# Turning attention's operands by VectorE blocks and transfers in place of TensorE transposes, in a two-layer hybrid trunk

**Profile.** How to read it: one execution, slowest core, us unless ns; L and a number is a source line. 1 busy time by engine, 2 the same in 40 slices (tenths; PEclk the granted TensorE clock), 3 DMA queues, 4 the chain that set the end, 5 groups by cost and what they waited for, 6 DMA issues and landing times.

```text
span 2828.2 us, 34002 instructions
## 1 busy us (share of the span) xinstructions
PE 2820.0 (100%) x13015; PEld 2315.2 (82%) x13015; DVE 1952.7 (69%) x2595; ACT 1512.0 (53%) x2115; POOL 275.3 (10%) x469
## 2 busy tenths in 40 slices
PE   9999999999999999999999999999999999999999
PEld 7788888888888888888887888888888888888887
DVE  6785555555666568889976755655556674788888
ACT  6454545555556556555654544455555555664544
POOL 2000110000112110211230001100001121100000
PEclk9999999999999999999999999999999999999999
DMA  8566666666666676777775666666666666766665
GB/s 245 175 200 180 180 187 188 183 184 180 190 181 181 195 230 198 222 242 229 232 223 177 196 177 186 186 184 183 184 185 186 179 187 193 224 204 227 230 218 176
DMA packets 295155, 559.04 MB, mean 198 GB/s; under 512 B 23672, under 2 KB 28416, under 8 KB 294992
## 3 DMA queue, kind: packets, MB, share of 16 engines
q1 hardware_dynamic: 272848, 525.40, 61.9%
q0 software_dynamic: 17456, 29.34, 3.4%
q10 hardware_dynamic: 4688, 2.13, 0.3%
HBM read 535.81 MB, written 8.39 MB: 192 GB/s over the span
## 4 chain that ended last, share of the span: by engine, by line
PE 98%; DVE 1%; DMA 1%; issue 0%; ACT 0%; SPq 0%; DVEq 0%
PE main L1512 77%; PE mixer L1512 20%; DMA w_raw<-in_w_out 0%; PE mixer L1542 0%; DVE w_lo L918 0%; PE mixer L1740 0%; DMA mix_Y<-in_x 0%; PE mixer L1697 0%; DVE mix_Y L914 0%; PE mixer L1724 0%; PE mixer L1687 0%; PE mixer L1760 0%; PE mixer L1725 0%; DVE w_lo L895 0%; ACT w_hi L547 0%
## 5 line engine op out<-in xcount | busy, mean ns | idle before, releaser
L1512 PE MATMUL main<-w_hi,act 128*128 128x512 f32 x6296 | 2027.9, 394 | 0.4 <-DVE w_lo L895 0.4
L1512 PEld LDWEIGHTS main<-w_hi,act 128*128 128x128 f32 x6296 | 1183.0, 188 | 252.9 <-issue 5.6
L1512 PE MATMUL main<-w_lo,act 128*128 128x512 f32 x3148 | 1226.8, 390 | 0.0
L895 DVE TENSOR_TENSOR w_lo<-w_raw,w_hi 128x1024 fp32r<-128x1024 f32 x672 | 812.4, 1225 | 560.5 <-ACT w_hi L547 558.0
L547 ACT ACTIVATE w_hi<-w_raw 128x1024 fp32r<-128x1024 f32 x672 | 695.1, 1055 | 377.6 <-DMA w_raw<-in_w_in 375.0
L1512 PEld LDWEIGHTS main<-w_lo,act 128*128 128x128 f32 x3148 | 592.1, 188 | 117.6
L688 ACT ACTIVATE w_hi<-w_raw 128x1024 fp32r<-128x1024 f32 x320 | 330.8, 1054 | 289.4 <-DVE w_raw L909 143.0
L918 DVE TENSOR_TENSOR w_lo<-w_raw,w_hi 128x1024 fp32r<-128x1024 f32 x320 | 378.1, 1219 | 43.5 <-ACT w_hi L688 39.6
L1512 PE MATMUL mixer<-w_hi,act 128*128 128x512 f32 x920 | 300.2, 389 | 1.7 <-DVE w_lo L918 1.7
L439 POOL DMA_DIRECT2D act_T<-blocks x304 | 174.8, 583 | 1146.0 <-DVE blocks L1215 1137.7
L1512 PEld LDWEIGHTS mixer<-w_hi,act 128*128 128x128 f32 x920 | 172.7, 188 | 38.8 <-DVE w_lo L918 2.9
(11 more groups left out here) (280 smaller groups left out, 1864.0 us busy)
## 6 DMA issues: line engine op xcount, KB each, us to landing
w_raw<-in_w_in SPq DMA_DIRECT2D x736, 512.0 KB, 3.6
w_raw<-in_w_out SPq DMA_DIRECT2D x256, 512.0 KB, 4.2
act_T<-blocks POOLq DMA_DIRECT2D x304, 32.0 KB, 3.4
out<-mix POOLq DMA_DIRECT2D x7, 1024.0 KB, 6.3
mix<-in_x POOLq DMA_DIRECT2D x4, 1024.0 KB, 7.3
mix<-out POOLq DMA_DIRECT2D x4, 1024.0 KB, 8.2
mix_Y<-in_x SPq DMA_DIRECT2D x7, 512.0 KB, 7.7
mix_Y<-blocks POOLq DMA_DIRECT2D x64, 32.0 KB, 3.2
```

Of the source, the lines that this page charges most:

```text
L895: dve.tensor_tensor(w_lo[:, n % RAW, :, :], w_raw[:, n % RAW, :, :], w_hi[:, n % HI, :, :].bitcast(F32), ALU.subtract).then_inc(w_lo_ready, 1)
L1512: return pe.matmul(out_, lhsT, rhs, start=start, stop=stop, skip_group_check=True)
```

**Timings so far.**

| | before |
|---|---|
| median time | 2827.49 us |
| profiled execution, span | 2828.2 us |
| TensorE busy | 2820.0 us (100%) |
| VectorE busy | 1952.7 us (69%) |
| ScalarE busy | 1512.0 us (53%) |
| GpSimd busy | 275.3 us (10%) |
| TensorE's share of the chain that ended last | 98% |
| w_lo (L895), mean of one | 1225 ns |
| w_hi (L547), mean of one | 1055 ns |
| from 1000 to 1410 us (the gate chunks of layer 0 end in it): VectorE busy | 352.20 us of 410 |
| block transpose of 128x1024 on VectorE (L1215) | 1245 ns |
| one move of a 32 KB block by GpSimd (L439) | 583 ns to issue |

**Reference program.**

```python
for layer in range(2):                                   # x: (1, 256, 4096) float32
    h = rms_norm(x, norm_w[layer])
    g_q,g_k,g_v,g_a,s_q,s_k,s_v,d_q,d_k,d_v,r_x,gate = split(h @ w_in[layer])
    y_gla  = gla_mixer(...)                              # gated linear attention
    # sliding window, 8 heads of 128, window 128:
    #   q = rms_norm(q) * q_norm; k = rms_norm(k) * k_norm
    #   p = exp(q k^T - slope*dist - m); o = p v / (sum p + exp(sink - m))
    y_swa  = swa_mixer(...)
    # differential, 8 heads, two maps of 64 channels each:
    #   q, k normed per map; p_c = softmax(q_c k_c^T - slope*dist)
    #   w = p_0 - lambda * p_1; o = rms_norm(w v)
    y_diff = diff_mixer(...)
    y_lru  = rglru_mixer(...)                            # recurrence over positions
    y = concat(y_gla, y_swa, y_diff, y_lru) * silu(gate) # 4 * 1024 columns
    x = x + y @ w_out[layer]                             # w_out: (4096, 4096)
```

**Modification.** The queries, keys and softmax weights of both attentions are turned on VectorE in 32x32 blocks (one instruction for each set) and placed by 16 small transfers a set. SyncE issues those of queries and keys from the same queue that issues the weights: for a sliding-window head before the weights of group 5, for differential heads before those of groups 2 and 9. GpSimd issues those of the softmax weights. The norm weights of queries are folded into those of keys. The last steps of a head hang at later groups. The first of the recurrence's gate chunks is turned the same way and multiplied in SBUF; the second stays with TensorE.

```diff
-    DIFF_PE = ({0: "turn", 1: "scores", 5: "wT", 6: "o"}, {7: "turn", 8: "scores", 12: "wT", 13: "o"})
-    DIFF_ACT = ({3: "turned", 6: "exp", 9: "out"}, {10: "turned", 12: "exp", 15: "out"})
-    DIFF_DVE = ({4: "scores", 6: "w", 7: "wT"}, {11: "scores", 12: "w", 14: "wT"})
+    DIFF_PE = ({1: "scores", 10: "o"}, {8: "scores", 17: "o"})
+    DIFF_ACT = ({3: "turned", 6: "exp", 13: "out"}, {10: "turned", 13: "exp", 19: "out"})
+    DIFF_DVE = ({4: "scores", 6: "w"}, {12: "scores", 13: "w"})
...
+            def move_blocks(src, dst, done):                       # on SyncE
+                out_ = dst.rearrange("p (k n) -> p k n", n=P)
+                in_ = src.rearrange("p (k n) -> p k n", n=P)
+                for a in range(4):
+                    for b in range(4):
+                        sp.dma_start(out_[b * 32:(b + 1) * 32, :, a * 32:(a + 1) * 32],
+                                     in_[a * 32:(a + 1) * 32, :, b * 32:(b + 1) * 32]).then_inc(done, 16)
+            def move_q(layer, i):
+                u = layer * 8 + i
+                sp.wait_ge(S["turned_q"], u + 1)
+                if u:
+                    sp.wait_ge(S["scores"], u)
+                move_blocks(s_qB, s_qT, S["moved_q"])
+            def move_qk(layer, head):
+                u = layer * 8 + head
+                sp.wait_ge(DF["turned_qk"], u + 1)
+                if u:
+                    sp.wait_ge(DF["scores"], u)
+                move_blocks(d_qkB, cut(1024, 512), DF["moved_qk"])
...
+                        if J_SWA <= j < J_SWA + 8 and g == 5:
+                            move_q(layer, j - J_SWA)
+                        if J_DIFF <= j < J_DIFF + 4 and g in (2, 9):
+                            move_qk(layer, (j - J_DIFF) * 2 + (g == 9))
                         if n >= 4:
                             weights(layer, j, g)
...
+            def move_p(layer, i):                                  # on GpSimd
+                u = layer * 8 + i
+                pool.wait_ge(S["turned_p"], u + 1)
...
+                move_blocks(s_pB.rearrange("p (k n) -> p k n", k=3), s_pT, S["moved_p"])
+            def move_w(layer, head):
...
+                pool.wait_ge(DF["turned_w"], u + 1)
...
+                move_blocks(d_wB.rearrange("p (k n) -> p k n", k=3), d_wT, DF["moved_w"])
...
                 if s == "turned":                                  # ScalarE, differential
-                    act.wait_ge(DF["turned"], u + 1)
-                    act.activation(d_qT, M[0][:, 0:256], ACT.Copy, scale=par[:, layer, Q_DQ:Q_DQ + 1])
-                    act.activation(d_kT, M[0][:, 256:512], ACT.Copy, scale=par[:, layer, Q_DK:Q_DK + 1]).then_inc(DF["qkT"], 1)
+                    act.wait_ge(DF["moved_qk"], (u + 1) * MOVES * 16)
...
+                    act.activation(d_kTs, d_kT, ACT.Copy, scale=par[:, layer, Q_DK:Q_DK + 1]).then_inc(DF["kT"], 1)
...
                     ins.then_inc(DF["qkn"], 1)                     # VectorE, "norm"
+                    dve.wait_ge(DF["qkn"], u + 1)
+                    dve.transpose(d_qkB, cut(512, 512)).then_inc(DF["turned_qk"], 1)
...
-            if g in (3, 5):
-                diff(layer, i * 2 + 1, "sq" if g == 3 else "norm")
+            if g in (4, 6):
+                diff(layer, i * 2 + 1, "sq" if g == 4 else "norm")
...
-                if g == 3:                                         # TensorE, sliding window
-                    pe.wait_ge(S["qn"], u + 1)
-                    for t in range(T):
-                        ins = pe.transpose(M[0][:, t * P:(t + 1) * P], s_qn[:, t * P:(t + 1) * P], ident[:, :])
-                    ins.then_inc(S["turned"], 1)
-                if g == 8:
-                    pe.wait_ge(S["p"], u + 1)
-                    for b in range(3):
-                        ins = pe.transpose(M[2][:, b * P:(b + 1) * P], s_p[:, b * P:(b + 1) * P], ident[:, :])
-                    ins.then_inc(S["pT"], 1)
...
-                if s == "turn":                                    # TensorE, differential
-                    pe.wait_ge(DF["qkn"], u + 1)
-                    for t in range(T):
-                        pe.transpose(M[0][:, t * P:(t + 1) * P], d_qn[:, t * P:(t + 1) * P], ident[:, :])
...
                 if s == "scores":
-                    pe.wait_ge(DF["qkT"], u + 1)
+                    pe.wait_ge(DF["kT"], u + 1)
...
-                if s == "wT":
-                    pe.wait_ge(DF["w"], u + 1)
-                    for b in range(3):
-                        ins = pe.transpose(M[3][:, b * P:(b + 1) * P], d_w[:, b * P:(b + 1) * P], ident[:, :])
-                    ins.then_inc(DF["wT"], 1)
...
-                        if j == J_GATE + 7 and g in (3, 6):
-                            turn_gated(layer, 6, g // 6, M[5])
```

More of the change, by code:

```diff
@@ L149, in hybrid_trunk @@
         s_qn, s_qT = cut(0, 256), cut(256, 256)
-        s_s, s_p, s_pT = cut(512, 384), cut(896, 384), cut(1280, 384)
+        s_s, s_p, s_pT = cut(512, 384), cut(896, 384), cut(3332, 384)
+        s_pB, s_qB = cut(2948, 384), cut(1920, 256)
         s_sm = small[:, 0:16]
@@ L163, in hybrid_trunk @@
         d_qT = cut(1024, 256)
-        d_kT = cut(1536, 256)
+        d_kT, d_kTs = cut(1280, 256), cut(1536, 256)
+        d_qkB = d_sq
         d_s = cut(1792, 768)
@@ L167, in hybrid_trunk @@
         d_w, d_wT = cut(3328, 384), cut(3712, 384)
+        d_wB = d_p[:, 0:384]
         d_osq = cut(4096, 256)
@@ L207, in hybrid_trunk @@
         S = {n: sem("swa_" + n) for n in
-             "sq ssq rstd qn turned qT scores s max neg p sink den rden pT pTc o y".split()}
+             "sq ssq rstd qn turned_q moved_q scores s max neg p sink den rden turned_p moved_p o y".split()}
         K = {n: sem("swak_" + n) for n in "ssq rstd kn turned kT".split()}
@@ L214, in hybrid_trunk @@
         DF = {n: sem("diff_" + n) for n in
-              "ssq sqk rstd qkn turned qkT scores s max neg p rp coef w0 w wT wTc o osq orstd y".split()}
+              "ssq sqk rstd qkn turned_qk moved_qk kT scores s max neg p rp coef w0 w turned_w moved_w o osq orstd y".split()}
         x_in = [sem(f"x_in{i}") for i in range(9)]
@@ L294, in hybrid_trunk @@
         MOVES = 16
-        BLOCK_SETS = 16
+        BLOCK_SETS = 17
         def rx_turned(layer, i):
@@ L305, in next_x_turned @@
         def next_x_turned(layer, n):
-            return layer * BLOCK_SETS + 8 + n + 1
+            return layer * BLOCK_SETS + 9 + n + 1
         def x_in_place(engine, layer, g):
@@ L333, in y_in_place @@
             elif g < 12:
-                engine.wait_ge(y_moved_last, (layer + 1) * MOVES * 16)
+                engine.wait_ge(y_moved_last, (2 * layer + 1) * MOVES * 16)
             else:
@@ L434, in move_blocks @@
             def move_blocks(src, dst, done):
-                out_ = dst.rearrange("p (k n) -> p k n", k=8)
+                out_ = dst.rearrange("p (k n) -> p k n", n=P)
                 for a in range(4):
@@ L452, in move_x @@
                 move_blocks(blocks if n < 7 else x_blocks, F[:, n * 1024:(n + 1) * 1024], x_moved if n < 7 else x_moved_last)
+            def move_p(layer, i):
+                u = layer * 8 + i
+                pool.wait_ge(S["turned_p"], u + 1)
+                if u:
+                    pool.wait_ge(S["o"], u)
+                move_blocks(s_pB.rearrange("p (k n) -> p k n", k=3), s_pT, S["moved_p"])
+            def move_w(layer, head):
+                u = layer * 8 + head
+                pool.wait_ge(DF["turned_w"], u + 1)
+                if u:
+                    pool.wait_ge(DF["o"], u)
+                move_blocks(d_wB.rearrange("p (k n) -> p k n", k=3), d_wT, DF["moved_w"])
             def load_x(layer, c):
@@ L497, in _ @@
                 move_rx(layer, 1)
-                for i in range(6):
+                for i in range(8):
+                    move_p(layer, i)
+                for i in range(7):
                     move_y(layer, i)
+                    for head in range(2 * i, 2 * i + 2 if i < 4 else 2 * i):
+                        move_w(layer, head)
                 load_x(layer, 0)
@@ L606, in swa @@
                     rsqrt(s_sm[:, 2:4], s_sm[:, 0:2], P, S["rstd"], u + 1)
-                if g == 7:
-                    act.wait_ge(S["turned"], u + 1)
-                    act.activation(s_qT, M[0][:, 0:256], ACT.Copy, scale=par[:, layer, Q_SQ:Q_SQ + 1]).then_inc(S["qT"], 1)
                 if g == 10:
@@ L652, in diff @@
                 if s == "turned":
-                    act.wait_ge(DF["turned"], u + 1)
-                    act.activation(d_qT, M[0][:, 0:256], ACT.Copy, scale=par[:, layer, Q_DQ:Q_DQ + 1])
-                    act.activation(d_kT, M[0][:, 256:512], ACT.Copy, scale=par[:, layer, Q_DK:Q_DK + 1]).then_inc(DF["qkT"], 1)
+                    act.wait_ge(DF["moved_qk"], (u + 1) * MOVES * 16)
+                    if u:
+                        act.wait_ge(DF["scores"], u)
+                    act.activation(d_kTs, d_kT, ACT.Copy, scale=par[:, layer, Q_DK:Q_DK + 1]).then_inc(DF["kT"], 1)
```

(85 more changed lines are left out.)

6 lines of the change are left out of this document (3 added, 3 removed).

**Forecast.** The prediction took TensorE to bound the kernel, busy for 2820 of 2828 us. From 2827 us it took 24 us of removed transposes and added 52 us of waits, giving 2855 us, range 2812 to 2878 us.

**After the run.** New time over old: 1.078, so slower.

The changed kernel takes 3047.3 us (median of four runs, 3045.8 to 3048.8) against 2827.1 us for the kernel before on the same chip: a ratio of 1.078 (95% interval 1.076 to 1.079), 220 us slower.

What follows compares the result with a forecast made beforehand.

Steps and rivals of the forecast that it cites:

- The wait that it summed to 52 us: TensorE's added wait in eight differential chunks: 5 to 7 us each, plus 1 or 2 us at the first head.
- A transpose costs 0.115 us, 208 of them 24 us: Gain on TensorE: 208 transposes removed from sliding window, differential attention and the gate, 0.115 us each, 24 us won.
- 16 small issues hold the queue for about 5.3 us: On SyncE's queue: 16 small transfers take about 5.3 us to issue, and the weights behind them wait.
- 5 to 7 us at the second head, 1 or 2 us at the first: Differential chunks: TensorE waits 5 to 7 us at the second head, 1 or 2 us more at the first.
- In sliding-window chunks the six buffers cover this: Sliding-window chunks: VectorE is early and six weight buffers cover the hold of SyncE's queue of about 5.3 us.
- 13 us had been counted as won: Softmax weights and first gate chunk off TensorE: 112 transposes fewer at 0.115 us each, 13 us.

**Why the prediction was wrong.**

The prediction was 2855 us (2812 to 2878) and slower; the kernel took 3047 us. It was right that the moves on SyncE's queue hold up the weights and that TensorE waits for these. The wait that it summed to 52 us was far too small: the issues of a set were taken at half their time, the wait at the first head of each chunk was nearly left out, and the slower clock behind each wait was taken at nothing.

**The main cause.** SyncE's queue carries the weights, and each set of queries and keys of differential attention (two heads to a chunk, one set each) stops it twice in a row: first until VectorE has turned the set, then for 16 issues. Without the moves of these sets, their queries and keys back on TensorE, the kernel took 2870.0 us: they cost 177 of the 220 us. What counts is the whole stretch without a weight transfer. A group of weights needs 3.6 us to land, 1.06 us for the high and 1.23 us for the low part, 5.9 us in all; six buffers last for six groups of 2.72 us (12 matmuls that start 0.227 us apart), 16.3 us. So it is an estimate from these rows that a stretch of some 16.3 - 5.9 = 10.4 us between two issues is covered and that what goes beyond stops TensorE. The runs bear this out in the differential chunks (the stretch is read at one first and one second head of a chunk):

| kernel | wait for the set | issues of a set | stretch without weights, first / second head | time |
|---|---|---|---|---|
| kernel before, with 16 needless issues added for each set of both attentions | no | 10.2 us | 10.3 / 10.3 us | 2868.7 us |
| queries and keys of differential attention on TensorE | no | no | - | 2870.0 us |
| the same, with 16 needless issues a set | no | 10.2 us | 10.3 / 10.3 us | 2878.7 us |
| changed kernel, one issue of 16 | yes | 0.6 us | 9.4 / 12.6 us | 2836.9 us |
| changed kernel, eight issues of 16 | yes | 5.1 us | 13.9 / 16.0 us | 2929.4 us |
| changed kernel | yes | 10.3 us | 19.0 / 21.9 us | 3047.3 us |

A needless issue is a transfer of the same kind that moves a constant and waits for no set; with one or eight issues of 16 the others are left out, and the scores are computed from blocks that were not moved. The kernels with differential queries and keys on TensorE and the changed kernel issue sliding window's moves in full; in the two with one and eight issues of 16 those are cut as well. What a stretch has over 10.4 us is close to what TensorE waits: 8.6 and 11.5 us in the changed kernel, where it waits 9.2 and 10.5 us, and 3.5 and 5.6 us with eight issues, where it waits 3.9 and 5.4 us. The needless issues alone cost 8.7 us for 16 sets in the changed kernel's schedule and 41.5 us for 32 in that of the kernel before, 0.5 and 1.3 us a set, so stretches of just over 10 us are not quite free. With a single issue left behind the wait the kernel took 210 us less than the changed kernel, and wait and issues together cost 177 us in the differential chunks: that is 220 us of loss less the 43 us that stayed with the differential queries and keys back on TensorE.

**"A transpose costs 0.115 us, 208 of them 24 us": about right.** Between the kernel before and the one with one issue of 16, TensorE's busy time falls from 2820.0 to 2799.1 us with the granted clock at 1.000 and 0.999: 20.9 us, 0.10 us each. It does not show in that kernel's time (2836.9 us), since its idle time grew by 28.1 us.

**"16 small issues hold the queue for about 5.3 us": the term that was mis-sized first.** The price came from loads out of HBM of 64 to 512 KB, 334 to 368 ns. Transfers of 8 or 16 KB within SBUF took 597 ns and started 0.64 us apart: 10.3 us. A nearer row was at hand, though of GpSimd's queue: its moves of 32 KB blocks within SBUF took 583 ns to issue in the kernel before. With half of the issues left out, so that the hold was about the predicted one (5.1 us), the kernel still took 2929 us and not 2855. So this price, at the sets of both attentions, explains 118 of the 192 us of the miss. Of the 74 us that are left, by an estimate from the trace of that kernel, 35 us are the clock, 17 us more waiting ahead of the scores (68.7 us where 52 had been summed), and 17 us short waits for low parts of weights; some 5 us stay unassigned.

**"5 to 7 us at the second head, 1 or 2 us at the first": the first head was missed.** VectorE turns its set at the end of the chunk before, and SyncE, which runs ahead of TensorE, comes to it 8.7 us too early. With the hold at 5.1 us the second heads made TensorE wait 5.1 to 6.3 us, as predicted, and the first heads, but for that of each layer's first chunk, 3.8 to 4.1 us. The timeline of TensorE in the changed kernel, at the first and the second head of one chunk:

```profile
929.08 1.65 PE L1581 MATMUL mixer<-mix 64*128 64x128 f32 x8 [9.17 <-ACT mix L701]
...
964.86 1.65 PE L1581 MATMUL mixer<-mix 64*128 64x128 f32 x8 [10.53 <-ACT mix L701]
966.45 0.79 PE L1581 MATMUL main<-w_hi,act 128*128 128x512 f32 x1
```

TensorE waits 9.2 and 10.5 us, about 20 us in a chunk where 6.5 us had been summed (52 us over eight chunks). At each layer's very first head it waits only 2.9 and 3.8 us; over all 16 heads these waits come to 146.8 us.

**Left out: the clock.** Behind each wait TensorE runs slower. The window view of the changed kernel shows it:

```profile
925.00:935.00 10.00, 5.92 (x24) 4.71 (x25) 4.71 (x4) 5.07 (x12) 1.56 (x3) 0.58 0.76 283
935.00:945.00 10.00, 9.78 (x43) 7.81 (x42) 8.63 (x18) 5.93 (x15) 7.68 (x14) 1.00 0.41 103
...
965.00:975.00 10.00, 10.00 (x39) 7.77 (x40) 6.48 (x9) 2.88 (x3) 0.00 (x0) 0.70 0.45 157
```

The granted clock is 0.58 of full in the stretch in which the first wait ends (at 929.1 us) and 0.70 in the one that starts as the second ends (at 964.9 us) and has TensorE busy throughout, a mix of the levels of 1.2 and 2.4 GHz, and 1.00 between. With the same 12807 matmul instructions TensorE is busy for 2847.7 us in the changed kernel and for 2799.1 us with one issue of 16: the clock costs 48.6 us, and idle time makes up the other 163.1 us between the two traces (3047.1 - 2847.7 against 2835.4 - 2799.1). With eight issues of 16 the busy time is 2834.4 us, so the clock costs 35 us there.

**"In sliding-window chunks the six buffers cover this": right for 12 sets, wrong for 4.** Two sets a layer are turned 5.8 us after SyncE has come to them. Sliding window's moves cost 35.5 us (2870.0 us with them, 2834.4 us with these queries back on TensorE as well). By the two traces the four chunks with these sets are 31.6 us longer, from 5.6 to 5.9 us of wait in each and the slower clock behind it, and the other twelve 6.0 us together.

**Assumed free: the softmax weights through GpSimd and the gate chunk.** With all queries and keys on TensorE this rest of the change took 2834.4 us, 7 us more than before, where 13 us had been counted as won. The gain came in the sliding-window chunks (0.33 us each for three transposes) and was lost in the differential ones, where TensorE waits for low parts, 2.1 us in the chunk read and 13.7 us in all eight. Which of VectorE's added or moved steps makes these late was not isolated and stays open.

**Wait and issue both hold the queue.** Nothing leaves SyncE's queue while it waits for a set, 8.7 us at a first head and 11.6 us at a second. The Trainium skill ("DMA: Bandwidth & Descriptors", section "Anatomy of one DMA — SWDGE (gpsimd) path", which describes transfers that GpSimd issues) says that the engines that move data do not wait on semaphores: "any semaphore wait happens on the issuing sequencer before dispatch". The trace agrees with it for SyncE. A small transfer took 0.60 us to issue beside 1.8 us from issue to landing, and a set 10.3 us. The same page of the Trainium skill (section "Issuing engines are not separate DMA queues") calls the time to initiate a transfer usually small beside the transfer itself; here it was a third of it, and the measurement decides.

**What to carry to other kernels.**

Before small transfers go to a queue that feeds the main loop, add for each place the wait in front of them and their issues, and compare the sum with what the buffers cover (buffers times the time of a step, less landing and preparation): here a stretch of just over 10 us cost 0.5 to 1.3 us a set, and one of mostly 19 to 22 us cost 11 us a set (177 us over 16). Take the price of an issue from a transfer of the same kind, since that of loads from HBM gave half of the measured hold (5.3 against 10.3 us), and add the slower clock that followed each long stop of TensorE. A wait that the profile puts down to a small copy can be a wait for what stands ahead of that copy in its engine's program.

**What the runs showed of the hardware.**

- A transfer of 8 or 16 KB from SBUF to SBUF took SyncE 597 ns to issue, 0.64 us from start to start; a 512 KB load from HBM took it 368 ns. Between 8 and 16 KB the size made next to no difference (medians of 597 and 601 ns).
- They landed 1.8 us after their issue and took little from the weights: landing of a weight group went from 3.6 to 3.9 us.
- Stops of TensorE of 9 to 11 us, 14 of them, each left a stretch of lower granted clock behind them (0.70 in the ten us after one of 10.5 us), though TensorE had full work on both sides, and so did those of 5.6 to 6.9 us in sliding window's chunks; the lower clock cost 49 us in sum over the changed kernel.
